# Letting a kept use take two fallen uses' coefficients in the expert stage of a streaming-encoder layer

### Which function is being tuned?

```python
def peer_experts(n, idx, gates, u_table, v_table):
    ...
        ue = jnp.take(u_table, ib, axis=0)
        a = jax.nn.gelu(jnp.einsum('td,thkd->thk', xb, ue), approximate=False)
        a = a * gb.astype(xb.dtype)
        ve = jnp.take(v_table, ib, axis=0)
        return jnp.einsum('thk,thkd->td', a, ve)
...
def reference(...):
        ...
        n = rmsnorm(h, g_peer[l]).reshape(Bn * S, D)
        idx, gates = peer_retrieve(n, peer_w_query[l], peer_sub_keys[l])
        h = h + peer_experts(n, idx, gates, peer_u[l], peer_v[l]).reshape(Bn, S, D)
    return rmsnorm(h, g_final)
```

### What does the change do?

Three uses of one expert are now found in two more cases: one early use with two late ones, and two early uses in different halves of the early tiles with one late use. Two of the three fall away, and the kept one, in tiles 32 to 63, has two numbers of fallen uses to look up. The first is carried in the low 16 bits of the looked-up value, the second in the high bits (`SECOND`). `use_tables` grows by about twenty operations on 128 x 128 tables, and the masks `one_two`, `two_one` and `first_of` stay until `late_table`. The two early quarters of fallen coefficients are now summed apart (`tab[:, 0]` and `tab[:, 1]`), and `early_sum` adds them. For sets 8 to 15, `second_lookups` multiplies with both tables in one product of 256 columns, and `seconds` does its masked sum and its spreading once for each of the two.

```diff
--- before.py
+++ after.py
@@ -53,6 +53,9 @@
 FOUR_EARLY, FOUR_LATE = 4 * ONE - 0.5, 4 * (ONE + HALF * P) - 0.5
 
 
+SECOND = 65536
+
+
 COLS = 512
 BLOCK = 4
 STAGES = (("v", 2, 4), ("pool", 2, 4), ("u", 2, 4), ("out", 4, 4), ("q", 4, 4), ("key", 16, 1),
@@ -150,6 +153,10 @@
     qy = at("qy", [P, 2, 2, TOK], F32, r_top + 6 * KB)
     use_sum = at("use_sum", [P, PAIRS, P], F32, r_top)
     use_tab = at("use_tab", [P, PAIRS, P], F32, r_top + 2 * KB)
+    one_two, two_one, first_of, packed = [
+        at(name, [P, P], F32, r_top + 4 * KB + 4 * P * n) for n, name in enumerate(("one_two", "two_one", "first_of", "packed"))]
+    tab_pair = at("tab_pair", [P, 2, P], F32, r_top + 4 * KB + 4 * P * 4)
+    packed_u = at("packed_u", [P, P], U32, r_top + 4 * KB + 4 * P * 4)
     r_top += 7 * KB
     top_v = at("top_v", [P, 2, TOPK], F32, r_top)
     top_i = at("top_i", [P, 2, TOPK], U32, r_top + 128)
@@ -205,6 +212,7 @@
     drop_n = at("drop_n", [P, 2], F32, region(32))
     nab = at("nab", [P, 2, TILES], F32, region(8 * TILES))
     more = at("more", [P, 2, FOUR, TOK], F32, r_prob)
+    more_second = at("more_second", [P, FOUR, TOK], F32, r_prob + 2 * KB)
     cst = at("cst", [P, N_CONST], F32, region(4 * N_CONST))
     rst = at("rst", [P, 8], F32, region(32))
     ln_st = at("ln_st", [P, 16], F32, region(64))
@@ -237,6 +245,13 @@
         ps_s = ctx.enter_context(nc.psum_tensor("ps_s", [P, 512], F32))
 
         second_ps = [ps_x[2], ps_s]
+
+        def second_at(s, n, second_use):
+            if s < SETS // 2:
+                return second_ps[s % 2][:, n % FOUR * P:n % FOUR * P + P]
+            first = (n % 2 * 2 + second_use) * P
+            return (second_ps, ps_x)[n % FOUR // 2][s % 2][:, first:first + P]
+
 
         def sem(name):
             return ctx.enter_context(nc.semaphore(name))
@@ -270,7 +285,7 @@
         iota_ok, nab_ok, dist_ok, oa_ok1, ob_ok, at_ps, oat_ok, ob_used = (
             sem("iota_ok"), sem("nab_ok"), sem("dist_ok"), sem("oa_ok1"), sem("ob_ok"), sem("at_ps"), sem("oat_ok"), sem("ob_used"))
         fix_ok, dup_ok = sem("fix_ok"), sem("dup_ok")
-        obd_ok, acc_ok = sem("obd_ok"), sem("acc_ok")
+        obd_ok, acc_ok, tsum_ok = sem("obd_ok"), sem("acc_ok"), sem("tsum_ok")
         drops_ok, drops_ps = sem("drops_ok"), sem("drops_ps")
         sums_ok, use_ok, late_ok = sem("sums_ok"), sem("use_ok"), sem("late_ok")
         tab_ok, lk_ps, lk_ok, vix_ok, gone_ok = sem("tab_ok"), sem("lk_ps"), sem("lk_ok"), sem("vix_ok"), sem("gone_ok")
@@ -577,7 +592,7 @@
             for s in range(SETS // 2):
                 gone_sums(s)
             act.wait_ge(cb_used, HALF)
-            act.activation(tab[:, 1], ps_t[0][:, 0:P], ACT.Copy).then_inc(tab_ok, 1)
+            act.activation(tab[:, :], ps_t[0][:, 0:2 * P].rearrange("p (q k) -> p q k", q=2), ACT.Copy).then_inc(tab_ok, 1)
             gelu_gates(1)
 
             act.wait_ge(fix_ok, 1)
@@ -777,37 +792,67 @@
                 dve.wait_ge(sums_ok, 1)
                 early, late = tab[:, 0], tab_late[:, :]
                 one_early, one_late = tab[:, 1], tab2[:, :]
+
+                def where(out_, t, op, limit, value):
+                    return dve.scalar_tensor_tensor(out_, t, limit, value, op, ALU.mult)
+
                 for half in range(2):
-                    last = dve.tensor_tensor((early, late)[half], use_sum[:, 2 * half], use_sum[:, 2 * half + 1], ALU.add)
-                link(last)
+                    dve.tensor_tensor((early, late)[half], use_sum[:, 2 * half], use_sum[:, 2 * half + 1], ALU.add)
+                where(first_of[:, :], use_sum[:, 0], ALU.is_lt, float(2 * ONE) - 0.5, use_sum[:, 0])
+                link(where(two_one[:, :], use_sum[:, 1], ALU.is_lt, float(2 * ONE) - 0.5, use_sum[:, 1]))
 
                 for half in range(2):
                     for q in range(2):
-                        last = dve.scalar_tensor_tensor(use_tab[:, 2 * half + q], (early, late)[half], THREE,
-                                                        use_sum[:, 2 * half + 1 - q], ALU.is_gt, ALU.mult)
-                link(last)
+                        where(use_tab[:, 2 * half + q], (early, late)[half], ALU.is_gt, THREE, use_sum[:, 2 * half + 1 - q])
+                where(one_early, early, ALU.is_lt, float(2 * ONE) - 0.5, early)
+                where(two_one[:, :], first_of[:, :], ALU.is_gt, 0.5, two_one[:, :])
+                link(where(one_late, late, ALU.is_lt, float(2 * ONE) - 0.5, late))
                 for half in range(2):
                     for q in range(2):
-                        last = dve.scalar_tensor_tensor(use_tab[:, 2 * half + q], (early, late)[half],
-                                                        (FOUR_EARLY, FOUR_LATE)[half], use_tab[:, 2 * half + q],
-                                                        ALU.is_lt, ALU.mult)
-                link(last)
-                dve.scalar_tensor_tensor(one_early, early, float(2 * ONE) - 0.5, early, ALU.is_lt, ALU.mult)
-                link(dve.scalar_tensor_tensor(one_late, late, float(2 * ONE) - 0.5, late, ALU.is_lt, ALU.mult))
-                link(dve.scalar_tensor_tensor(cross[:, :], one_early, 0.5, one_late, ALU.is_gt, ALU.mult))
-                dve.tensor_tensor(tab[:, 0], early, cross[:, :], ALU.add)
-                link(dve.scalar_tensor_tensor(one_early, one_late, 0.5, one_early, ALU.is_gt, ALU.mult))
-                link(dve.tensor_tensor(tab_late[:, :], late, one_early, ALU.add))
+                        where(use_tab[:, 2 * half + q], (early, late)[half], ALU.is_lt, (FOUR_EARLY, FOUR_LATE)[half],
+                              use_tab[:, 2 * half + q])
+
+                where(one_two[:, :], late, ALU.is_gt, float(2 * ONE) - 0.5, one_early)
+                where(two_one[:, :], one_late, ALU.is_gt, 0.5, two_one[:, :])
+                link(where(cross[:, :], one_early, ALU.is_gt, 0.5, one_late))
+                where(one_two[:, :], late, ALU.is_lt, THREE, one_two[:, :])
+                where(first_of[:, :], two_one[:, :], ALU.is_gt, 0.5, first_of[:, :])
+                dve.tensor_tensor(early, early, cross[:, :], ALU.add)
+                link(where(one_early, one_late, ALU.is_gt, 0.5, one_early))
+                dve.tensor_tensor(packed[:, :], one_two[:, :], two_one[:, :], ALU.add)
+                dve.tensor_tensor(late, late, one_early, ALU.add)
+                dve.tensor_tensor(use_tab[:, 0], use_tab[:, 0], two_one[:, :], ALU.add)
+                link(dve.tensor_tensor(use_tab[:, 1], use_tab[:, 1], first_of[:, :], ALU.add))
+                dve.tensor_copy(packed_u[:, :], packed[:, :])
+                dve.tensor_tensor(late, late, first_of[:, :], ALU.add)
+                link(dve.tensor_scalar(one_late, packed[:, :], 0.5, float(LATE), ALU.is_gt, ALU.mult))
+                dve.tensor_scalar(packed_u[:, :], packed_u[:, :], TOK - 1, None, ALU.bitwise_and)
+                link(dve.tensor_tensor(early, early, one_late, ALU.add))
+                link(dve.tensor_copy(one_late, packed_u[:, :]))
                 for q in range(PAIRS):
-                    ins = dve.tensor_tensor(use_tab[:, q], (early, late)[q // 2], use_tab[:, q], ALU.subtract)
+                    dve.tensor_tensor(use_tab[:, q], (early, late)[q // 2], use_tab[:, q], ALU.subtract)
+                link(dve.tensor_scalar(one_late, one_late, 1.0, float(SECOND), ALU.add, ALU.mult))
+                link(where(packed[:, :], packed[:, :], ALU.is_gt, 0.5, one_late))
+                for q in (2, 3):
+                    ins = dve.scalar_tensor_tensor(use_tab[:, q], use_tab[:, q], float(SECOND - 1), packed[:, :], ALU.min, ALU.add)
                 ins.then_inc(use_ok, 1)
 
+            def early_sum():
+
+                dve.wait_ge(tab_ok, 1)
+                dve.tensor_tensor(packed[:, :], tab[:, 0], tab[:, 1], ALU.add).then_inc(tsum_ok, 1)
+
             def late_table():
 
-                dve.wait_ge(tab_ok, 1)
+                dve.wait_ge(tsum_ok, 1)
                 dve.wait_ge(cd_used, HALF)
-                link(dve.scalar_tensor_tensor(cross[:, :], cross[:, :], 0.5, tab[:, 1], ALU.is_gt, ALU.mult))
-                dve.tensor_tensor(tab2[:, :], ps_t[1][:, 0:P], cross[:, :], ALU.add).then_inc(late_ok, 1)
+                dve.scalar_tensor_tensor(cross[:, :], cross[:, :], 0.5, packed[:, :], ALU.is_gt, ALU.mult)
+                dve.scalar_tensor_tensor(first_of[:, :], two_one[:, :], 0.5, tab[:, 0], ALU.is_gt, ALU.mult)
+                dve.scalar_tensor_tensor(one_two[:, :], one_two[:, :], 0.5, packed[:, :], ALU.is_gt, ALU.mult)
+                link(dve.scalar_tensor_tensor(two_one[:, :], two_one[:, :], 0.5, tab[:, 1], ALU.is_gt, ALU.mult))
+                dve.tensor_tensor(tab_pair[:, 1], one_two[:, :], two_one[:, :], ALU.add)
+                link(dve.tensor_tensor(cross[:, :], cross[:, :], first_of[:, :], ALU.add))
+                dve.tensor_tensor(tab_pair[:, 0], ps_t[1][:, 0:P], cross[:, :], ALU.add).then_inc(late_ok, 1)
 
             def lookup(n):
 
```

(39 more changed lines are left out.)

### Where does the old version spend its time?

One profiled execution on the slowest core, in us unless ns is written; L12 is line 12 of the kernel. 1 busy time (PEld: TensorE's weight loads), 2 busy tenths in 40 slices (PEclk: granted clock), 3 DMA queues, 4 the chain that ended last, 5 costly groups with the idle time before them and its releaser, 6 DMA issues.

```text
span 768.7 us, 7717 instructions; the slowest of 8 cores (765.6 to 768.7 us)
## 1 busy us (share of the span) xinstructions
PE 595.7 (77%) x2818; PEld 308.8 (40%) x2818; DVE 337.5 (44%) x902; ACT 159.0 (21%) x423; POOL 203.7 (26%) x138
## 2 busy tenths in 40 slices
PE   4999989788899999987866656343353299999865
PEld 1544533333355654433422545342353244454311
DVE  3011010111012110012467999999999959343201
ACT  0110100112112111002201999510481000000001
POOL 3000000000000000000133558949286555334410
PEclk9899998999999999999986558655556599999999
DMA  9999999999999999999999999999999999999994
GB/s 276 337 340 341 335 332 343 342 341 329 342 340 345 341 329 344 345 340 343 332 335 345 338 333 340 338 343 330 343 339 339 329 331 337 339 334 332 339 344 140
DMA packets 37193, 254.86 MB, mean 332 GB/s; under 512 B 5597, under 2 KB 5853, under 8 KB 6486
## 3 DMA queue, kind: packets, MB, share of 16 engines
q1 hardware_dynamic: 18436, 131.86, 50.8%
q0 software_dynamic: 18576, 122.25, 46.9%
q10 hardware_dynamic: 144, 0.26, 0.2%
HBM read 265.81 MB, written 0.52 MB: 346 GB/s over the span
## 4 chain that ended last, share of the span: by engine, by line
PE 39%; DMA 34%; DVE 25%; issue 1%; ACT 0%; SPq 0%; POOLq 0%; DVEq 0%
DMA w_raw<-weights 24%; DVE raw_slots L994 12%; PE ps_g L1377 9%; PE ps_g L1106 9%; PE ps_g L1092 8%; DMA raw_slots<-peer_v,v_idx 7%; DVE z_slot L994 4%; DMA raw_slots<-peer_u,idx 3%; PE ps_t L1116 3%; PE ps_x L1166 2%; PE ps_s L1146 2%; DVE ps_x L816 1%; PE ps_x L1304 1%; DVE hgd_slot L994 1%; DVE ob_c L772 1%
## 5 line engine op out<-in xcount | busy, mean ns | idle before, releaser
L1106 PE MATMUL ps_g<-w_raw,op 128*64 128x512 f32 x512 | 124.1, 612 | 21.3 <-DMA w_raw<-weights 21.2
L356 POOL DMA_INDIRECT z_slot<-peer_u,idx x18 | 34.5, 1919 | 382.9 <-DVE idx L746 366.9
L994 DVE SCALAR_TENSOR_TENSOR raw_slots<-raw_slots,n 128x2048 f32<-128x2048 f32 x41 | 93.0, 2293 | 3.4 <-DMA raw_slots<-peer_u,idx 3.2
L356 POOL DMA_INDIRECT raw_slots<-peer_u,idx x41 | 75.2, 1835 | 24.5 <-DVE raw_slots L994 14.0
L1377 PE MATMUL ps_g<-raw_slots,foldc 128*64 128x512 f32 x312 | 72.1, 599 | 8.3 <-DMA raw_slots<-peer_v,v_idx 8.2
L1092 PE MATMUL ps_g<-w_raw,xg 128*128 128x512 f32 x128 | 61.1, 639 | 10.9 <-DMA w_raw<-weights 10.9
L1106 PEld LDWEIGHTS ps_g<-w_raw,op 128*64 128x64 f32 x512 | 33.6, 138 | 80.7 <-issue 49.9
L368 POOL DMA_INDIRECT raw_slots<-peer_v,v_idx x39 | 44.3, 1135 | 55.7 <-PE ps_g L1377 28.6
L1304 PE MATMUL ps_x<-use_tab,oat 128*128 128x128 f32 x128 | 27.3, 387 | 39.8 <-DVE ps_x L816 29.1
L1116 PEld LDWEIGHTS ps_t<-cst,ysb 128*128 128x128 f32 x304 | 37.7, 195 | 33.2 <-issue 30.8
L1106 PE MATMUL ps_g<-w_raw,hgd 128*64 128x512 f32 x128 | 35.1, 672 | 17.6 <-DMA w_raw<-weights 17.5
(11 more groups left out here) (258 smaller groups left out, 806.6 us busy)
## 6 DMA issues: line engine op xcount, KB each, us to landing
w_raw<-weights SPq DMA_DIRECT2D x120, 1024.0 KB, 33.2
memf<-mem_f SPq DMA_DIRECT2D x1, 2048.0 KB, 37.2
x_fm<-x_win SPq DMA_DIRECT2D x1, 1024.0 KB, 6.3
poolw<-pool_w SPq DMA_DIRECT2D x1, 1024.0 KB
keyf<-keys SPq DMA_DIRECT2D x1, 1024.0 KB, 27.4
raw_slots<-peer_u,idx POOLq DMA_INDIRECT x41, 23.9
raw_slots<-peer_v,v_idx POOLq DMA_INDIRECT x39, 15.3
z_slot<-peer_u,idx POOLq DMA_INDIRECT x18, 21.9
```

Of the source, the lines that this page charges most:

```text
L356: pool.indirect_dma_start(slot[n % SLOTS], None, peer_u, bass.IndirectOffsetOnAxis(ap=idx[:, i, k:k + 1], axis=0)).then_inc(rows_in[n % SL ...
L994: dve.scalar_tensor_tensor(rows, rows, 1.0, n3[:, :], ALU.mult, ALU.mult, accum_out=dots[:, i, k:k + 1]).then_inc(dot_ok, 1)
L1106: ins = pe.matmul(bank[half, :], a, w, start=j == 0 and n < 2, stop=last and n >= 2)
```

### What were the times without the change?

| | before |
|---|---|
| median of 3 runs | 773.16 us (771.84 to 793.22) |
| profiled execution: time / span of its slowest core | 770.53 us / 768.7 us |
| spans of the 8 cores | 765.6 to 768.7 us |
| mean granted TensorE clock of the cores | 0.875 to 0.881 |
| busy share of the span: TensorE / VectorE / ScalarE / GpSimd | 77% / 44% / 21% / 26% |
| moved by DMA | 254.86 MB at 332 GB/s |
| chain that ended last: TensorE / DMA / VectorE | 39% / 34% / 25% |

### Faster or slower?

Change in run time: +0.39%.

The changed kernel took 775.18 us (median of 16 runs, 772.83 to 801.12) against 771.48 us for the kernel before on the same chips (16 runs, 769.42 to 793.22). The ratio is 1.0039 with a 95% interval of 1.0026 to 1.0053: 3.0 us slower. All ratios here leave out those executions of either kernel in which a die ran longer at a lower granted clock. The profiled execution took 774.74 us; the spans of its eight cores are 767.8 to 772.6 us, mean 771.0, against 767.3 before.

A forecast was written before the change was run, and what follows sets the result against it. The prediction took the DMA engines to hold the end, with TensorE about to take over: 2.8 us saved at best, likeliest 1 us as 9 us of TensorE delay met 9.0 us of waiting, giving 772.0 us, between 768.5 and 775.5.

The forecast's parts named there:

- The saved bytes: Gather queue, v rows: 116 rows, 0.95 MB, no longer read, 2.8 us off the DMA's end at 342 GB/s.
- The overlap of VectorE's delay with TensorE's waiting: On v rows, TensorE falls 9 us behind, absorbed by 9.0 us of remaining waiting; end moves -2.8 us at best, likeliest -1.
- VectorE's added time: Use tables on VectorE: about 20 more 128x128 operations at 0.25 us each, near 5 us.
- TensorE's added time for the doubled late lookups: Late half's second lookups, 256 columns instead of 128: 0.4 us per four-use set, 3.3 us for eight sets.
- The stall of 0.7 us: First late set: VectorE's doubled second lookups mostly fit into its pauses, leaving 0.7 us of stall.
- That TensorE works without a pause from the start on the v rows until after 720 us: TensorE on the v rows: VectorE's u rows set its start, then no pause until after 720 us.
- The way to the other side: 256-column lookups cost twice, 7 us in all, VectorE's tables 6 us: TensorE 14 us late, about 775 us; no chance given.

### Why was the prediction wrong?

Main cause: the change puts 6.5 us on VectorE while it works without a pause through the u rows, and this reaches the end through the DMA queue. Slots are freed later, the gathers are issued later, and between 600 and 640 us the DMA engines run dry for 5.2 us (0.2 before). That is more than the 2.8 us that the saved rows give. A like delay alone, 6.8 us of idle operations on VectorE in the kernel before, cost 7.7 us (interval 5.5 to 9.9). All operations of the change with the saved rows read again cost 5.2 us. With the time given back (shorter dot products of four tiles, the sum of the early tables moved ahead by two tiles) the changed kernel was 1.9 us faster than before.

The prediction said 772.0 us from a kernel at 773.16, a gain of about 1 us. The time of 775.18 us lies in its range of 768.5 to 775.5, but only by luck: the kernel before took 771.48 us over the same runs, and the change made it 3.0 us slower. Step by step:

- The saved bytes, 116 rows and 0.95 MB, 2.8 us: right. The mean of the cores is 0.95 MB less. With these rows read again and all else as in the change, the kernel took 2.2 us more.
- The overlap of VectorE's delay with TensorE's waiting: this step failed. The prediction took a DMA share of 0.99 as proof that the engines would stay full, charged VectorE's delay to TensorE alone, and set it against TensorE's 11.8 us of waiting for rows, so that the end would move by -2.8 us at best and likeliest by -1 us. But the rows themselves came later. With the idle operations alone in the kernel before, TensorE still waited 12.0 us for rows (12.2 before), and the whole delay came out at the end. A full share shows that the queue is not empty, not how far it is ahead. That can be read from the time from a gather's issue to its landing. In the kernel before, core 1, 580 to 590 us (gather queue; then issues with the median us to landing):

```profile
q0 software_dynamic: 466, 3.36, 98.8%
...
z_slot<-peer_v,v_idx POOLq DMA_INDIRECT x3, 21.9
...
raw_slots<-peer_v,v_idx POOLq DMA_INDIRECT x1, 21.4
```

and 610 to 620 us:

```profile
q0 software_dynamic: 562, 3.06, 99.4%
...
z_slot<-peer_v,v_idx POOLq DMA_INDIRECT x3, 11.1
...
hgd_slot<-peer_v,v_idx POOLq DMA_INDIRECT x1, 11.8
```

The lead shrinks from about 22 us to 11 to 13 us although the share is 99% in both. That is just where VectorE frees the last slots of the u rows, and an estimate says why it shrinks. On core 7 of the kernel before, GpSimd issued eight gathers in the 25.7 us from 589.16 to 614.85 us. A v tile is about 55.1 MB / 64 = 0.86 MB, so 6.9 MB went into the queue while the engines, at 339 GB/s, moved 8.7 MB; the lead fell by some 5 us in this stretch before any change. With the change eight gathers took 29.3 us (593.60 to 622.94 us). In the changed kernel, core 7, 610 to 620 us:

```profile
q0 software_dynamic: 505, 2.60, 74.9%
...
raw_slots<-peer_v,v_idx POOLq DMA_INDIRECT x3, 8.2
hgd_slot<-peer_v,v_idx POOLq DMA_INDIRECT x1, 8.6
```

A gather now lands 8.2 to 8.6 us after its issue and the queue's share is 74.9%. So a lead of 11 us had little to spare: at 8 us some of the engines already stand still.

The Trainium skill says in "DMA: Bandwidth & Descriptors", in the section "Anatomy of one DMA — SWDGE (gpsimd) path", that DMA engines do not wait on semaphores and that any wait is held by the issuing sequencer before dispatch. The trace agrees: on core 7 GpSimd stood 6.02 us before the gather that it issued at 600.61 us, waiting for a slot of VectorE's, where the same wait of the kernel before was 3.55 us. The kernel before and the changed one:

```profile
589.16 2.22 POOL L368 DMA_INDIRECT raw_slots<-peer_v,v_idx  x1 [3.55 <-DVE raw_slots L994]
```

```profile
600.61 2.22 POOL L383 DMA_INDIRECT raw_slots<-peer_v,v_idx  x1 [6.02 <-DVE raw_slots L1056]
```

- VectorE's added time, put near 5 us: 6.5 us. The table operations were well sized, 4.1 us at 0.2 us from start to start. What was overlooked is a new handshake: the sum of the early tables stood directly ahead of the step that needs TensorE's products of it, and VectorE stood still for 2.17 us. With the sum put two u tiles sooner, the missed DMA time at 600 to 640 us fell from 5.2 to 2.2 us and the kernel took 773.49 us, ratio 1.0022.
- TensorE's added time for the doubled late lookups, put at 0.4 us for a set of four uses: mis-sized, it was 0.84 us (1.93 against 1.09 us), 6.7 us for eight sets. The 0.4 us was worked out from no row. It hardly mattered: with one late lookup instead of two, TensorE waited 9.4 instead of 3.5 us for rows and the kernel took 775.14 us, ratio 1.0060, no faster than the change.
- The stall of 0.7 us that TensorE was given before the first late set did not show in the chain of waits.
- That TensorE works without a pause from the start on the v rows until after 720 us: not so ahead of 640 us, where it was busy for 30.56 of 40 us on core 1 of the kernel before. Its first product with a v row started 10.1 us behind the start of the last u tile's dot product, in both kernels; so VectorE sets this start, as the prediction said.
- The way to the other side, 775 us, named the right time by luck and for another reason. It had TensorE 14 us late and setting the end, by dearer lookups and tables. A set of lookups did take the 0.84 us more that this needs, but TensorE still waited 3.5 us for rows, and taking the second lookup out gained nothing.

### What carries over to other kernels?

A DMA share of 0.99 is no slack. Read how long a transfer takes from issue to landing in the stage before you add work to the engine that frees its buffers; where that lead is shortest, each added microsecond may come out at the end, though the engine that waits for the data has time to spare. When an operation is split between two engines, place the half that the other engine waits for at least one round trip ahead: here, putting the sum two tiles sooner removed a wait of 2.2 us. Saved bytes are worth their full time only if nothing they need delays the transfers that are left.

### What did the runs show of the hardware?

- An issue of a gather on GpSimd took 0.99 us when VectorE was idle or had small operations, 1.94 us during its dot products and 3.06 us while it added v tiles to the output. The Trainium skill says in "GPSIMD Engine Reference", in the section "1. Specifications", that GpSimd's SBUF interfaces are shared with VectorE, with contention from its instructions in a 2-port perf mode or with two SBUF inputs. Both of these kinds of VectorE operation have two SBUF inputs, and the durations fit that, though no run here takes them apart.
- Four products of 256 columns with 128 columns of weights, eight records in the trace, took 1.93 us (0.241 us a record) against 1.09 us (0.136 us a record) for four of 128 columns, both at the granted clock 1.00, 2.4 GHz. Here the product of twice the width cost 1.93 / 2.18 = 0.89 of two narrow ones.
